# Row sums of squares of x: half of the columns on ScalarE, half on VectorE

### What does this kernel compute?

```python
def rms_norm(x, g):
    xf = x.astype(jnp.float32)
    y = xf * lax.rsqrt(jnp.mean(xf * xf, axis=-1, keepdims=True) + EPS)
    return (y * g.astype(jnp.float32)).astype(x.dtype)
...
def pool_mixer(xn, w, scale):
    # per group: trailing-window mean (2/4/8/16 tokens) minus the token,
    # a 256x256 map per group, a scale per channel
    ...
def reference(x, ...):                      # DEPTH = 2
    h = x
    for l in range(DEPTH):
        hn = rms_norm(h, norm_mix_g[l])
        if l < N_A_LAYERS:                  # layer 0
            h = h + pool_mixer(hn, pool_w[l], pool_scale[l])
        else:                               # layer 1
            h = h + window_attention(hn, ...)
        h = h + sq_relu_mlp(rms_norm(h, norm_mlp_g[l]), w_up[l], w_down[l])
    return rms_norm(h, norm_f_g)
```

### Which lines change?

Each row sum is made of two parts. ScalarE squares and sums columns 512 to 1023 and the epsilon column. VectorE multiplies columns 0 to 511 by themselves and sums them, waits for ScalarE's part and adds the two, and it is this addition that now releases GpSimd. VectorE does this for tile 0 ahead of the copy of the band patch, and for tile 1 behind the scaling of the bands of tile 0.

```diff
--- before.py
+++ after.py
@@ -176,7 +176,7 @@
         cols = sb("cols", [P, N_COLS])
         zeros = acts[:, :, :].rearrange("p c n -> p (c n)")[:, 0:WARM_N].bitcast(F32)
         ident, mean_ones = sb("ident", [P, P]), sb("mean_ones", [P, P])
-        x_sumsq, x_rstd = sb("x_sumsq", [P, 2]), sb("x_rstd", [P, 2])
+        x_sumsq, x_rstd, x_first_sum = (sb(n, [P, 2]) for n in ("x_sumsq", "x_rstd", "x_first_sum"))
         mean3, inv_var3 = sb("mean3", [P, 2]), sb("inv_var3", [P, 2])
         mean4, var4, rstd4 = sb("mean4", [P, 2]), sb("var4", [P, 1]), sb("rstd4", [P, 1])
         neg_max, denom, inv_denom = (sb(n, [P, 4, 4]) for n in ("neg_max", "denom", "inv_denom"))
@@ -278,7 +278,7 @@
         cols_in_sem, pool_w_in_sem, xT_full, xT_copied = (
             sem(n) for n in ("cols_in", "pool_w_in", "xT_full", "xT_copied"))
         rel_in, ident_set, bv_in, gf_in = (sem(n) for n in ("rel_in", "ident_set", "bv_in", "gf_in"))
-        first_piece_in = sem("first_piece_in")
+        first_piece_in, x_half_squared = sem("first_piece_in"), sem("x_half_squared")
         raw_in = [sem(f"raw_in{i}") for i in range(RAW // 2 + len(LATE))]
         w_hi_first_half, w_hi, w_lo = sem("w_hi_first_half"), sem("w_hi"), sem("w_lo")
         multiplied = sem("multiplied")
@@ -417,8 +417,8 @@
             act.activation(x_squares[0][:, D + 1:D + 2], x[0:ROWS[0], 0, D:D + 1], ACT.Square)
             for t in range(2):
                 act.wait_ge(x_in[t], 16)
-                act.activation(x_squares[t][:, 0:D + 1], x[0:ROWS[t], t, 0:D + 1], ACT.Square,
-                               accum_out=x_sumsq[0:ROWS[t], t:t + 1]).then_inc(x_squared, 1)
+                act.activation(x_squares[t][:, 0:D + 1 - HB], x[0:ROWS[t], t, HB:D + 1], ACT.Square,
+                               accum_out=x_sumsq[0:ROWS[t], t:t + 1]).then_inc(x_half_squared, 1)
 
             for i in range(4):
                 t, k = i // 2, i % 2
@@ -1034,12 +1034,24 @@
             dve.wait_ge(bands_made, 1)
             first_windows = bands[0][:, :].rearrange("p (g n) -> p g n", n=OUT_T)
             dve.tensor_copy(first_windows, windows[0:ROWS[0], :, 0:OUT_T]).then_inc(bands_made, 1)
+            def x_row_sum(t):
+                rows = slice(0, ROWS[t])
+                dve.wait_ge(x_in[t], 16)
+                then_next(dve.tensor_tensor_reduce((tmp_a, tmp_s)[t][rows, 1, :], x[rows, t, 0:HB], x[rows, t, 0:HB],
+                                                   1.0, 0.0, ALU.mult, ALU.add, x_first_sum[rows, t:t + 1]))
+                dve.wait_ge(x_half_squared, t + 1)
+                dve.tensor_tensor(x_sumsq[rows, t:t + 1], x_sumsq[rows, t:t + 1], x_first_sum[rows, t:t + 1],
+                                  ALU.add).then_inc(x_squared, 1)
+
+            x_row_sum(0)
             dve.wait_ge(first_bands_in, 16)
             dve.wait_ge(bands_made, 2)
             dve.tensor_copy(first_windows[:, :, FIRST:FIRST + LOOK],
                             first_bands[:, :].rearrange("p (g n) -> p g n", n=LOOK)).then_inc(bands_made, 1)
             dve.wait_ge(bands_made, 3)
             for t in range(2):
+                if t == 1:
+                    x_row_sum(1)
                 dve.wait_ge(x_rstd_done, t + 1)
                 dve.tensor_scalar(bands_r[t][:, :], bands[t][:, :], x_rstd[0:ROWS[t], t:t + 1], math.sqrt(D),
                                   ALU.mult, ALU.mult).then_inc(bands_scaled, 1)
```

### Where does the old version spend its time?

How to read it: one execution, slowest core, us unless ns; L and a number is a source line. 1 busy time by engine, 2 the same in 40 slices (tenths; PEclk the granted TensorE clock), 3 DMA queues, 4 the chain that set the end, 5 groups by cost and what they waited for, 6 DMA issues and landing times.

```text
span 307.6 us, 4994 instructions; the slowest of 8 cores (305.1 to 307.6 us)
## 1 busy us (share of the span) xinstructions
PE 298.9 (97%) x1902; PEld 276.1 (90%) x1902; DVE 251.6 (82%) x351; ACT 217.2 (71%) x348; POOL 11.2 (4%) x29
## 2 busy tenths in 40 slices
PE   8999999999998999999999999999999999999992
PEld 4989999999998999999999889778888889898982
DVE  3498999999399976778767789888988899998724
ACT  3695777765277766576655688887999999966702
POOL 5000001010000000000002020000000000000000
PEclk9999999999999999999999999999999999999999
DMA  6999999999948997666675999199999999999401
GB/s 161 262 362 319 323 321 299 247 287 275 350 146 286 307 336 279 262 227 200 257 243 177 260 279 352 23 293 363 271 335 320 346 347 330 331 358 336 186 0 68
DMA packets 12375, 82.46 MB, mean 268 GB/s; under 512 B 1664, under 2 KB 1808, under 8 KB 2880
## 3 DMA queue, kind: packets, MB, share of 16 engines
q1 hardware_dynamic: 11488, 79.96, 78.5%
q0 software_dynamic: 608, 1.99, 3.5%
q10 hardware_dynamic: 256, 0.19, 0.2%
HBM read 80.83 MB, written 1.31 MB: 267 GB/s over the span
## 4 chain that ended last, share of the span: by engine, by line
issue 45%; PE 33%; DVE 12%; DMA 7%; POOL 1%; ACT 1%; POOLq 0%; DVEq 0%; ACTq 0%
PE banks L700 15%; PE banks L707 9%; DMA raw<-in_weights 7%; DVE split L1021 5%; DVE tmp_s L1090 2%; DVE tmp_a L1086 2%; DVE sq L1095 2%; PE banks L658 2%; PE banks L688 2%; PE banks L676 1%; PE banks L760 1%; DVE square_sum L1076 1%; PE banks L768 1%; PE banks L770 1%; PE banks L769 1%
## 5 line engine op out<-in xcount | busy, mean ns | idle before, releaser
L1021 DVE TENSOR_TENSOR split<-raw,split 128x1024 fp32r<-128x1024 f32 x130 | 154.9, 1221 | 25.3 <-ACT split L406 24.9
L406 ACT ACTIVATE split<-raw 128x1024 fp32r<-128x1024 f32 x128 | 130.6, 1053 | 35.7 <-PE banks L707 22.5
L700 PE MATMUL banks<-sq,split 128*128 128x384 f32 x256 | 50.5, 339 | 1.6 <-DVE sq L1095 1.6
L700 PE MATMUL banks<-acts,split 128*128 128x384 f32 x256 | 50.8, 340 | 0.0
L700 PEld LDWEIGHTS banks<-sq,split 128*128 128x128 f32 x256 | 43.0, 189 | 1.8 <-DVE sq L1095 1.8
L700 PEld LDWEIGHTS banks<-acts,split 128*128 128x128 f32 x256 | 43.4, 189 | 0.6 <-DVE acts L1055 0.3
L707 PEld LDWEIGHTS banks<-sq,split 128*128 128x128 f32 x256 | 33.0, 191 | 0.0
L707 PE MATMUL banks<-sq,split 128*128 128x192 f32 x256 | 33.0, 271 | 0.0
L707 PEld LDWEIGHTS banks<-acts,split 128*128 128x128 f32 x256 | 32.6, 191 | 0.0
L707 PE MATMUL banks<-acts,split 128*128 128x192 f32 x256 | 32.6, 271 | 0.0
L768 PE MATMUL banks<-split,sq 128*128 128x256 f32 (+1 forms) x96 | 30.5, 318 | 0.0
(11 more groups left out here) (167 smaller groups left out, 384.2 us busy)
## 6 DMA issues: line engine op xcount, KB each, us to landing
raw<-in_weights SPq DMA_DIRECT2D x64, 1024.0 KB, 9.5
raw_layer<-in_weights SPq DMA_DIRECT2D x5, 1024.0 KB, 12.1
raw_query<-in_weights SPq DMA_DIRECT2D x4, 1024.0 KB, 11.7
pool_w<-in_pool_w SPq DMA_DIRECT2D x1, 1024.0 KB, 9.5
raw<-in_weights SPq DMA_DIRECT2D x2, 512.0 KB, 12.9
diag_dram<-diag POOLq DMA_DIRECT2D x1, 768.0 KB, 12.7
x<-in_x_tok SPq DMA_DIRECT2D x1, 512.0 KB, 6.5
bias<-diag_dram POOLq DMA_DIRECT2D x2, 256.0 KB, 14.4
```

Of the source, the lines that this page charges most:

```text
L406: act.activation(split[:, p % SPLIT, 0, :], raw_pair(j)[:, p % 2, :], ACT.Copy).then_inc(w_hi, 1)
L700: pe.matmul(dst[:, 0:2 * L0], hi[:, c, :], moving[:, c, :], start=first and c == 0, stop=False)
L1021: dve.tensor_tensor(split[:, p % SPLIT, 1, :], raw_pair(p // 2)[:, p % 2, :], split[:, p % SPLIT, 0, :].bitcast(F32), ALU.subtract).then_i ...
```

### How fast was the old version?

| what | value |
|---|---|
| time, median of 2 runs | 308.27 us (307.81 to 308.74) |
| the profiled execution: its own time | 309.33 us |
| its span, slowest core (core 5) | 307.6 us |
| spans of the cores | 305.1 to 307.6 us |
| PE busy | 298.9 us (97%) |
| DVE busy | 251.6 us (82%) |
| ACT busy | 217.2 us (71%) |
| POOL busy | 11.2 us (4%) |
| HBM read | 80.83 MB, 267 GB/s over the span |
| chain that ended last, L676 (x times bands) | 1% of the span |

### What was predicted before the run?

TensorE was taken to set the pace where the change acts. 0 to 0.1 us from tile 0's bands, nothing from tile 1 and VectorE's work hidden in waits took 308.27 us to 308.2 us, range 307.5 to 309.0 us.

### Did it help?

Run time stayed within half a per cent, up by 0.40%.

The changed kernel takes 309.75 us (median of 43 runs) against 308.47 us for the kernel before (42 runs). Taken without the runs in which one half of the chip was granted a lower clock, the ratio is 1.0040, with a 95% interval of 1.0024 to 1.0056: about 1.2 us slower. That lies far inside 2%, but it is outside the range of the prediction and on its other side.

A forecast was written before the change was run, and what follows sets the result against it.

The forecast's parts named there:

- the sum, 0 to 0.1 us less: Whole kernel: 0 to 0.1 us for tile 0's bands, nothing for tile 1, VectorE's work hidden in waits; of 308.27 us.
- Hardly any of it reaches the end: First band matmuls: the bands come earlier, but the filler matmul holds TensorE until 7.97 us, so 0 to 0.1 us gained.
- VectorE's added 1.5 us: VectorE's extra work was to fall into its waits of 1.54 and 2.03 us.
- The gain on the way to the scaled bands: Tile 0, from x landing: sum ready near 6.15 instead of 6.45 us, bands scaled about 0.3 us earlier, near 7.3 us.
- The chain does not leave TensorE: Front of the kernel: waits run from warm-up through transposes, filler and band matmuls on TensorE alone, which sets the pace.
- The way to the other side: VectorE's product with row sum takes say 1.5 us, each tile's bands come 0.5 us late: about 308.8 us.

### Why was the prediction wrong?

**The main cause.** The change made the kernel 1.2 us slower because its new 8-byte tile x_first_sum was allocated ahead of sq0 and sq1 and moved both by 32 bytes in SBUF. sq0 and sq1 hold the squares that the two MLPs multiply by their second weight matrix, in 32 pieces of weights each. At the new place TensorE takes 2.300 us for a piece in the stage on sq0, where it took 2.280, and 1.407 us in the stage on sq1, where it took 1.390. The first stage lost 0.64 us and the second 0.46 us. The part of layer 1 between them went from 87.06 to 87.16 us, which makes 1.20 us in all. An unused tile of the same size, added to the kernel before with no instruction, took the ratio to 1.0030 (1.0015 to 1.0046) with the same slower pace; the whole change, with its half sums in a tile that was already there, ran at 1.0008 (0.9990 to 1.0026) with the pace of before. Moving sq0 alone slowed the stage on sq0 alone. For sq1 and for the 0.10 us in between, the tile responsible was not tested by itself.

**The step that failed** was the sum, 0 to 0.1 us less. The prediction added up what the change does to the engines around the first row sums, found 0 to 0.1 us and made that the whole kernel's. It had no term for what the declaration of a tile does to the other tiles, although the diff shows the new name in the middle of the allocations and sq0 allocated last. In a stage whose chain is TensorE alone for 70 us, each nanosecond of a matmul comes out at the end, and nothing later took it back.

**"Hardly any of it reaches the end" held**, for the work. The matmuls of the second tile of x with its bands started at 10.60 us before and 10.63 us after (slowest cores), and with every tile at its old place the whole change was not distinguishable from nothing (1.0008, 0.9990 to 1.0026). VectorE's added 1.5 us fell into its waits for GpSimd as forecast: on the slowest cores these were 1.54 and 2.03 us before and 0.62 and 0.69 us after.

**The gain on the way to the scaled bands was mis-sized.** The prediction had the scaled bands of the first tile about 0.3 us earlier after the landing of x. From the start of the square to the end of the scaling it was 2.29 us and became 2.13 us, 0.16 us less. ScalarE's half took 0.64 us and its read-out remained, VectorE's half took 0.69 us (0.72 was forecast), but the read-outs, the hand-over and the addition took 0.30 us, not the 0.1 us that was given to them: the sum stood 0.99 us after the landing, where 0.85 was forecast and 1.15 measured before.

**"The chain does not leave TensorE" held for the core that was read and not for all.** The prediction read one core, where matmuls on zeros and the transposes kept TensorE at work until after the bands were scaled. In the kernel before, four of the eight cores already started the band matmuls of the first tile only 0.06 us after their bands were scaled. In the changed kernel's slowest core the chain ran from the landing of x over both sums, GpSimd and the scaling to TensorE, which stood 0.53 us for the bands. That core's x landed 0.15 us later than before and its route was 0.16 us shorter, so its band matmuls started at 7.74 us, where they had started at 7.75 us. On such a core the gain can reach TensorE; but over the eight cores the stage that follows, the group maps, starts anywhere from 11.7 to 12.8 us in either kernel, so that no run here could show a gain of this size in the total. One core's margin is not the margin of all eight.

**The way to the other side was the wrong one.** A slow product with row sum on VectorE, 1.5 us, was named, with 308.8 us as the total. It took 0.69 us for 512 columns, hardly more than a plain product (448 columns took 0.63 us). The risk was not in the new instruction's time at all. The range, 307.5 to 309.0 us, was made from the front alone and ended below the 309.75 us measured.

### What carries over to other kernels?

Before a diff is judged by its work, look at its declarations: a new tile ahead of large ones moves them, and here 32 bytes cost 1.2 us, where 0.1 us was the most that the work was expected to bring. When a profile shows the same instructions taking longer in a stage that the diff does not touch, compare starts of the same instruction stage by stage, and then compare the tiles' addresses before looking for contention. To measure a small change by itself, keep the layout fixed, with its new tile in an old one or behind all the others; and try an unused tile alone as the control.

### What did the runs show of the hardware?

The pace of fp32r matmuls depended on where in SBUF the tiles stood: by 0.9% in the stage on sq0 (2280 ns for a piece at the old place, 2300 ns moved by 32 or 64 bytes, 2283 ns moved by 128 bytes, 2280 ns again moved by 1024), and by up to 1.4% in the stage on sq1 (two pieces took 2780 ns at the old place, 2813 ns moved by 32 bytes, 2820 by 64, 2813 by 128, 2780 again by 1024). Cores at full clock agreed to a nanosecond a piece. In the stage on sq0 that tile is the moving operand, of 384 and 192 columns, and it was moved alone. In the stage on sq1 that tile is the stationary operand, and it was moved only together with others; moving sq0 alone left that stage's pace as it was. The first half of the first MLP, whose tile acts did not move, took 61.68 us from one instruction to another before and after.

The Trainium skill, in "SBUF — State Buffer", section "The DMA port swizzle", gives SBUF 16-byte cachelines, with a penalty for an access that crosses to a new line. Every address here is a multiple of 32 bytes, so all layouts begin on such a line, and by this alone they would run alike; the traces have 2280 and 2300 ns.

In "TensorE: Matmul & The Clock Gate", section "Step-by-step: what each phase is for", the Trainium skill says that TensorE has two independent read ports into SBUF, one for the moving operand and one for weight loads, and that the loads take no read bandwidth from the running matmul. No run here shows whether the two reads meet, so it stays open whether the pace hangs on the tile's own address or on its distance from the weights in the tile split, or from what ScalarE and VectorE read and write at the same time. A run that moves split and the other tiles of the stage together with sq0 would tell these apart; it was not made.
